# A minimum over sixteen candidates, by one reduction or by four minima of halves

**Profiler page.** How to read it: one execution, slowest core, us unless ns; L and a number is a source line. 1 busy time by engine, 2 the same in 40 slices (tenths; PEclk the granted TensorE clock), 3 DMA queues, 4 the chain that set the end, 5 groups by cost and what they waited for, 6 DMA issues and landing times.

```text
span 1665.8 us, 19379 instructions
## 1 busy us (share of the span) xinstructions
PE 1604.2 (96%) x7048; PEld 1187.4 (71%) x7048; DVE 1180.4 (71%) x2540; ACT 329.4 (20%) x702; POOL 639.0 (38%) x536
## 2 busy tenths in 40 slices
PE   8999999999999997999999898999999999999996
PEld 7788877987555584788887775666666666656784
DVE  4443148315778987999996888887756865577897
ACT  2301014211111202211121565100100010012442
POOL 2000000000565663536546222663755564454440
PEclk9999999999999998999999999999999999999998
DMA  8613400494999997989999867999999999999994
GB/s 303 208 57 109 138 32 1 169 336 151 337 387 398 350 404 262 330 338 389 386 345 409 279 191 234 374 409 410 409 410 410 410 409 410 410 408 409 341 360 140
DMA packets 153673, 510.56 MB, mean 307 GB/s; under 512 B 14519, under 2 KB 41144, under 8 KB 144964
## 3 DMA queue, kind: packets, MB, share of 16 engines
q0 software_dynamic: 74672, 271.55, 42.3%
q1 hardware_dynamic: 78908, 237.79, 38.5%
HBM read 497.71 MB, written 16.29 MB: 309 GB/s over the span
## 4 chain that ended last, share of the span: by engine, by line
PE 87%; DVE 6%; DMA 5%; issue 1%; ACT 1%; ACTq 0%
PE ps L776 86%; DMA arena<-in_u_cols_dram 3%; DVE arena L1665 1%; PE ps L788 1%; DVE arena L1749 1%; DVE arena L1683 1%; DMA arena<-in_v_tab_dram 1%; DVE arena L1672 1%; DVE hotg L1672 1%; DMA arena<-in_w_o_dram 1%; DVE arena L1357 0%; DVE arena L1354 0%; ACT arena L1090 0%; DMA arena<-in_mem_dram 0%; DVE rs L1346 0%
## 5 line engine op out<-in xcount | busy, mean ns | idle before, releaser
L776 PE MATMUL ps<-arena 128*128 128x256 f32 (+6 forms) x5384 | 1295.3, 401 | 28.2 <-DMA arena<-in_u_cols_dram 6.3
L776 PEld LDWEIGHTS ps<-arena 128*128 128x128 f32 (+2 forms) x5384 | 925.3, 187 | 378.9 <-issue 181.7
L735 POOL DMA_INDIRECT arena<-in_u_tab_dram,experts x256 | 315.3, 1232 | 628.0 <-DVE dots L1683 335.6
L747 POOL DMA_INDIRECT arena<-in_v_tab_dram,experts x256 | 313.2, 1223 | 180.0 <-DVE arena L1709 124.2
L1709 DVE SCALAR_TENSOR_TENSOR arena<-arena,coef 128x1024 f32<-128x1024 f32 x242 | 312.1, 1290 | 68.5 <-DMA arena<-in_v_tab_dram,experts 68.1
L1683 DVE CUSTOM_DVE_ANT_0 arena<-arena 128x1024 f32<-128x1024 f32 x256 | 312.4, 1224 | 62.7 <-DMA arena<-in_u_tab_dram,experts 62.5
L1090 ACT ACTIVATE arena<-ps 128x256 f32<-128x256 f32 (+2 forms) x204 | 85.3, 421 | 677.1 <-PE ps L776 651.2
L1090 ACT ACTIVATE arena<-ps,bT 128x128 f32<-128x128 f32 (+2 forms) x68 | 36.6, 538 | 294.7 <-PE ps L776 294.7
L1757 DVE TENSOR_TENSOR v_low<-arena,v_high 128x1024 fp32r<-128x1024 f32 x45 | 55.1, 1223 | 32.5 <-ACT a_high L1252 32.4
L776 PE MATMUL ps<-v_low,a_high 128*128 128x512 f32 x180 | 75.4, 419 | 0.7 <-DVE a_low L1759 0.7
L1251 ACT ACTIVATE v_high<-arena 128x1024 fp32r<-128x1024 f32 x45 | 47.7, 1060 | 120.9 <-DMA arena<-in_v_tab_dram 114.1
(11 more groups left out here) (148 smaller groups left out, 1019.0 us busy)
## 6 DMA issues: line engine op xcount, KB each, us to landing
arena<-in_u_cols_dram SPq DMA_DIRECT2D x128, 512.0 KB, 6.8
arena<-in_v_tab_dram SPq DMA_DIRECT2D x128, 512.0 KB, 6.8
arena<-in_w_in_dram SPq DMA_DIRECT2D x37, 1024.0 KB, 5.7
arena<-in_w_pq_dram SPq DMA_DIRECT2D x8, 1024.0 KB, 7.3
arena<-in_w_o_dram SPq DMA_DIRECT2D x8, 1024.0 KB, 9.5
gates_kept<-arena SPq DMA_DIRECT2D x16, 512.0 KB, 3.6
arena<-gates_kept SPq DMA_DIRECT2D x8, 1024.0 KB, 10.3
beta_copies<-beta_rows SPq DMA_DIRECT2D x1, 4608.0 KB
```

The lines of the kernel that those rows point to most:

```text
L735: nc.gpsimd.indirect_dma_start(out=u_ring[:, n % ROWS, :], out_offset=None, in_=u_tab[0], in_offset=bass.IndirectOffsetOnAxis(ap=experts[: ...
L747: nc.gpsimd.indirect_dma_start(out=v_ring[:, n % ROWS, :], out_offset=None, in_=v_tab[0], in_offset=bass.IndirectOffsetOnAxis(ap=experts[: ...
L776: return nc.tensor.matmul(dst, lhsT, rhs, start=start, stop=stop, skip_group_check=True)
```

**Starting point.**

| what | us |
|---|---|
| median of 3 runs (lowest to highest) | 1669.53 (1666.44 to 1671.09) |
| the profiled execution, its own time | 1667.56 |
| span of that execution | 1665.8 |
| TensorE matmuls busy | 1604.2 (96%) |
| VectorE busy | 1180.4 (71%) |
| GpSimd busy | 639.0 (38%) |
| ScalarE busy | 329.4 (20%) |
| chain of work that ended last, TensorE's share | 87% |

**Reference program.**

```python
v1, i1 = lax.top_k(s1, PEER_TOPK)
v2, i2 = lax.top_k(s2, PEER_TOPK)
cand = (v1[..., :, None] + v2[..., None, :]).reshape(n_tok, PEER_HEADS, PEER_TOPK * PEER_TOPK)
sc, ic = lax.top_k(cand, PEER_TOPK)
e1 = jnp.take_along_axis(i1, ic // PEER_TOPK, axis=-1)
e2 = jnp.take_along_axis(i2, ic % PEER_TOPK, axis=-1)
experts = (e1 * PEER_KEYS + e2).reshape(n_tok, PEER_HEADS * PEER_TOPK)
gate = jax.nn.softmax(sc, axis=-1).reshape(n_tok, PEER_HEADS * PEER_TOPK).astype(h.dtype)
...
act = jax.nn.gelu(jnp.einsum('tkd,td->tk', u_tab[ec], xc), approximate=False)
return jnp.einsum('tk,tkd->td', gc * act, v_tab[ec])
```

**Modification.** The reduction over the sixteen candidates becomes four two-operand minima, the first three in place in the tile of candidates and each waited for before the next, the last into the result. One pair more is dealt between the decodes of the dense tiles (45 for 44), and one fewer in the last stage (49 for 50); a decode that was hung on pair 139 is hung on pair 140.

```diff
-TOP_PAIRS = 44
+TOP_PAIRS = 45
...
-LATE_DEAL = ((0, 4), (4, 9), (28, 25), (57, 50))
+LATE_DEAL = ((0, 4), (4, 9), (28, 24), (57, 49))
...
-TOP_PAIR = {40: 4, 80: 6, 108: 8, 139: 10, 166: 12, 198: 14}
+TOP_PAIR = {40: 4, 80: 6, 108: 8, 140: 10, 166: 12, 198: 14}
...
                 into = found if first < GN else keys_raw[:, first - GN:first - GN + STEP_PAIR]
-                c.add(nc.vector.tensor_reduce(into, pick.rearrange("p x k a s -> p s x k a"), AX.X, ALU.min))
+                for n in (TOPK // 2, TOPK // 4, TOPK // 8):
+                    c.link(nc.vector.tensor_tensor(pick[:, :, :, 0:n, :], pick[:, :, :, 0:n, :], pick[:, :, :, n:2 * n, :], ALU.min))
+                c.add(nc.vector.tensor_tensor(into.rearrange("p s x k -> p x k s"), pick[:, :, :, 0, :], pick[:, :, :, 1, :], ALU.min))
```

**Forecast.** TensorE was taken as the limit, with DMA engines full before the one-hots. Minima at 1.23 against 1.22 us and a 2.4 us pair, mostly covered by a 2.09 us wait, left about 0.5 us lost: 1670.0 us, range 1666.0 to 1674.0.

**Effect.** About level: a run takes 0.16% more time than it did.

The changed kernel takes 1669.93 us (median of 21 runs, 1668.07 to 1674.58), the kernel before, run beside it, 1667.14 us (21 runs, 1665.81 to 1671.09). The ratio is 1.0016 with a 95% interval of 1.0009 to 1.0022: slower by 2.8 us, little but clear of the noise. The profiled execution after has a span of 1668.0 us against 1665.8, so 2.2 us of loss can be followed in the two traces.

What follows compares the result with a forecast made beforehand.

Steps and rivals of the forecast that it cites:

- VectorE is seldom the limit from 700 to 915 us: First half of the table dots: TensorE busy 208.67 of 215 us, VectorE 199.75, DMA engines at 0.97.
- The halves run at the fast pace of the 16-bit exclusive-or: In each decode's minimum: about 0.53 ns an element over some 145 ns fixed; halves cost 420, 280, 210 and 200 ns.
- The last minimum of 64 elements takes about 200 ns, so a decode costs nothing more: In each decode: four minima with added waits take 1.23 us against 1.22, under 2 us either way over 16 calls.
- The pair costs about 2.4 us of VectorE ahead of the one-hots: Moved ahead of the one-hots: a dot of 1.22 and a weighing of 1.28 us, plus 1 MB of gathered rows.
- A wait of 2.09 us for the first spread product covers most of it: At the first spread product: VectorE's wait of 2.09 us was counted as covering most of the pair's 2.4 us.
- The last stage gives nothing back for losing a pair, as TensorE is full there: Last stage: TensorE has no gap from 1035 to 1450 us, 415 of 415, so one pair fewer gains nothing.
- 0 to 2 us lost, about 0.5 us: Whole kernel: expected loss of 0 to 2 us, likeliest about 0.5; chance 0.86 of staying within 0.3%.

Runs made afterwards that it cites:

- VectorE made late: Kernel before, with eight linked exclusive-ors of the candidates' tile with itself put on VectorE just ahead of the one-hots: 1671.97 us, ratio 1.0022.
- the last minimum in a row: The whole change, but the last minimum writes its 64 results side by side, so other rows are gathered; against the kernel before: 1668.86 us, ratio 1.0008.

**Why the prediction held in the time, and which of its steps failed.**

The main cause of the outcome, 2.8 us slower (ratio 1.0016, 1.0009 to 1.0022): VectorE comes later to the one-hots, the tables with which TensorE spreads the gates when its first half of the table dots is done, and TensorE stands idle for them. In the changed kernel's profile TensorE waits 3.83 us there and then runs the first spread products at the lower clock; before, the first of them waited for no one-hots. The one-hots start 5.7 us later, and the first spread product is taken over 5.1 us later. With the kernel before left whole and 5.8 us of exclusive-ors, whose results nothing uses, put on VectorE at that place, TensorE waited 3.80 us and the time rose by 3.7 us (ratio 1.0022, 1.0011 to 1.0034): lateness of VectorE there makes such a loss without any added DMA. What makes VectorE late, the minima, the pair's own time or its gathered rows, is shown only in part.

The forecast was 1670.0 us, no change that counts, and 1669.93 us was measured. That the ratio stays within 0.3% came out as forecast. The nearness of the two times is luck: 1670.0 is 0.5 us above 1669.53, the median of three runs of the kernel before, which took 1667.14 us in 21 runs beside the change. Point by point, where a pair is one gathered row of the first table and one of the second:

- *VectorE is seldom the limit from 700 to 915 us*, by its busy time over the whole stretch. This average holds two stages. From 700 to 860 us, where the decodes lie, VectorE was busy for 158.1 of 160 us in the profile before. From 860 to 916 us it was busy for 42.6 of 56 us and waited for gathered rows.
- *The halves run at the fast pace of the 16-bit exclusive-or.* So they did for the first three: 425, 292 and 225 ns for 512, 256 and 128 elements, where 420, 280 and 210 had been worked out.
- *The last minimum of 64 elements takes about 200 ns, so a decode costs nothing more.* This is the term that was mis-sized (0.53 ns an element over 145 ns would even make 179 ns): it took 446 ns, and a decode 1.53 us against 1.26. The fixed cost was taken from operations that write neighbours, but this one writes results that alternate between two places 64 bytes apart. With the same inputs and results written side by side it took 215 ns and the decode 1.29 us. Ten decodes lie between 640 us and the one-hots. The two of gathered tiles, hung on pairs, pay 0.27 us each; the eight of the dense tiles, each followed by a dot, pay 0.19 us. That is 2.1 us, and with the minima alone the stretch of decodes took 203.0 us where it took 201.0. The page "Vector Engine (DVE) Microarchitecture Reference" of the Trainium skill, section "5.2 Measured stream behaviour on trn2", has a destination of 4-byte words that hops with every element at 1.71 to 2.51 ns a column against 1.054; the direction agrees with this trace, where the extra is larger, 231 ns over 64 results, 3.6 ns each, for results of two bytes.
- *The pair costs about 2.4 us of VectorE ahead of the one-hots.* So it does in the stretch of decodes: 203.4 us with the pair alone, and 205.4 us with both parts, 4.4 us more than before. But between the decodes and the one-hots VectorE waited for gathered rows for 12.9 to 14.9 us in all six profiles, so its own times don't simply add up at the one-hots. And two executions of the same instructions differed by 3 us there. The profiles don't split the 5.7 us.
- *A wait of 2.09 us for the first spread product covers most of it.* This step failed in its reading. The spread product is itself made from VectorE's one-hots, so when VectorE is late the wait moves along: VectorE came 5.7 us later and still waited 1.50 us. The slack was what lay between the one-hots being ready, at about 921.0 us (the first one-hots' operations start at 918.75 us and the next batch at 920.96), and the end of TensorE's dots, which ScalarE took over at 922.37 us: roughly 1.3 us. Past that, TensorE stood idle: for 3.83 us in the changed kernel.
- *TensorE's clock* was not in the sum. After those 3.83 us its granted clock was 0.50 from 926 to 932 us, the lower of its levels, 1.2 GHz, and sixteen products took 3.60 us in place of 2.07. The page "TensorE: Matmul & The Clock Gate" of the Trainium skill says in "Part 1: The HAM clock gate" that the throttled state is the default and activity releases it; the idle time ahead of the fall agrees.
- *The last stage gives nothing back for losing a pair, as TensorE is full there.* Held: it took 628.5 to 628.6 us with 50 pairs and with 49.
- *0 to 2 us lost, about 0.5 us.* Too small: 2.8 us were lost. Only the time was inside its range, 1666.0 to 1674.0 us.

Why 5.1 us at this place became 2.2 us between the two profiled executions: the one before lost 2.7 us in its last stage, 631.3 us against 628.6. Its granted clock was 0.73 over the six microseconds from 1035 us, which is an estimated 1.6 us (0.27 of six), and it waited 0.73 us for VectorE's low part of a block at 1629 us. The other profiles had full clock there, so that is a matter of one execution.

What stays open is the split. The minima alone gave 1.0003 (0.9994 to 1.0012), which makes it unlikely that they are the whole loss; the pair alone gave 1.0009 (0.9998 to 1.0021), and neither is clear of zero. In the profile of the minima alone, VectorE left the decodes 1.9 us later than in an execution without them and ended its last pair at the same time, as the waits for rows between took up the difference; but with the pair moved as well, the minima's 2.0 us did show at the last pair. Whether the pair costs by VectorE's time or by its gathered bytes, which land through DMA engines that are full there (a share of 1.02 from 860 to 920 us in the profile before), isn't told apart.

**What to carry to other kernels.**

A wait of an engine is slack only if what it waits for doesn't depend on that engine's own work: follow the wait one step back before counting it. An operation's added time may not reach a later point if a wait that can shrink lies between: here some 13 us of waiting for rows lay between the decodes and the one-hots, and an average over the whole stretch hid it. When an operation is split into shorter ones, look at the layout of the short ones' results, since at 64 elements the write order alone made 446 or 215 ns. And before an operation is moved between stages, see whether the stage that loses it has an engine that would stop sooner; here the last stage had none.

**What the runs showed of the hardware that was not expected.**

A minimum of 64 two-byte elements, written alternately to places 64 bytes apart, took 446 ns, more than the same operation on 512 elements in runs (425 ns) and twice the 215 ns of the same 64 written side by side. TensorE's granted clock fell to 0.50 after 3.83 us of idle time in the changed kernel (0.50 from 926 to 932 us), and after 3.80 us with VectorE made late (0.50 from 932 to 934 us). After 0.9 to 1.9 us at the same place (the minima alone, the pair alone, the last minimum in a row) it stayed at 1.00. The length of one gap doesn't tell the two apart: after the same 1.79 us of idle time at the start of the last stage the mean over the six microseconds from 1035 us was 0.73 in the profile before, and 1.00 in the changed kernel's.
